# The second layer norm of both layers: statistics split over two engines, and overlapped with the odd projection in layer 0

**Profiler page.** The page is one execution under the profiler, slowest core; times in us unless marked ns, Lnnn a source line. Parts: engine busy times, 40 slices in busy tenths (PEclk is TensorE's granted clock), DMA queues, the critical chain, the costliest instruction groups (busy, mean ns, idle before and its releaser), DMA issues. The chain is left out here.

```text
span 2226.0 us, 52149 instructions
## 1 busy us (share of the span) xinstructions
PE 2016.2 (91%) x20968; PEld 1318.1 (59%) x20968; DVE 980.8 (44%) x1949; ACT 421.4 (19%) x866; POOL 506.7 (23%) x701
## 2 busy tenths in 40 slices
PE   9999999959999997699998988899899599999990
PEld 5666654437777775466555555666444377777770
DVE  2433133452222222669767778344434522222227
ACT  2223221110000000201225545333311100000000
POOL 0000000015555554011010000011000055555550
PEclk9999999969999999699999999899999699999995
DMA  5111215259989984511030001555062499888934
GB/s 161 49 39 29 94 40 229 102 198 335 353 270 302 321 277 102 201 37 34 19 123 7 7 6 34 222 213 211 2 245 105 177 332 333 278 277 279 367 75 176
DMA packets 147042, 370.56 MB, mean 166 GB/s; under 512 B 13169, under 2 KB 72705, under 8 KB 144881
## 3 DMA queue, kind: packets, MB, share of 16 engines
q1 hardware_dynamic: 111568, 284.48, 34.1%
q0 software_dynamic: 32080, 80.02, 14.0%
q10 hardware_dynamic: 3280, 4.45, 0.5%
HBM read 318.54 MB, written 50.38 MB: 166 GB/s over the span
## 5 line engine op out<-in xcount | busy, mean ns | idle before, releaser
L336 PE MATMUL PS<-xT,W 128*128 128x352 f32 x960 | 285.2, 459 | 0.8 <-DMA xT<-in_xT 0.5
L922 POOL DMA_INDIRECT acc<-yst,idxy x150 | 242.0, 1613 | 128.7 <-POOL idxy L919 117.2
L1014 DVE STREAM_TRANSPOSE yst<-yst 128x256 f32<-128x256 f32 x150 | 66.9, 446 | 410.7 <-PE PS L950 404.7
L336 PEld LDWEIGHTS PS<-xT,W 128*128 128x128 f32 x960 | 182.2, 190 | 103.0 <-issue 1.8
L532 PE MATMUL PS<-wo,yT 128*128 128x512 f32 x512 | 234.5, 606 | 0.8 <-ACT zG L347 0.8
L950 PE MATMUL PS<-xT,yst 128*32 128x256 f32 x3648 | 212.3, 384 | 4.2 <-DVE yst L1014 3.2
L961 PE MATMUL PS<-w,yst 128*32 128x256 f32 x3360 | 203.4, 379 | 1.9 <-DVE yst L1029 1.9
L1155 PE MATMUL PS<-xT,W 128*128 128x352 f32 (+1 forms) x672 | 201.3, 462 | 1.2 <-ACT xT L1111 1.2
L896 POOL DMA_INDIRECT yst<-xm,idx x154 | 154.4, 1003 | 123.4 <-POOL idx L893 120.9
L995 ACT ACTIVATE yst<-PS 128x128 f32<-128x128 f32 x150 | 41.6, 277 | 734.2 <-PE PS L950 734.2
L950 PEld LDWEIGHTS PS<-xT,yst 128*32 128x32 f32 x3648 | 143.9, 111 | 60.7 <-issue 8.4
(11 more groups left out here) (387 smaller groups left out, 2336.4 us busy)
## 6 DMA issues: line engine op xcount, KB each, us to landing
xT<-in_w_exp_in SPq DMA_DIRECT2D x24, 2048.0 KB, 16.0
w<-in_w_exp_out SPq DMA_DIRECT2D x22, 2048.0 KB, 16.6
yT<-in_w_exp_in SPq DMA_DIRECT2D x20, 2048.0 KB, 13.7
wo<-in_w_exp_in SPq DMA_DIRECT2D x20, 2048.0 KB
xrn<-in_w_exp_out SPq DMA_DIRECT2D x10, 2048.0 KB, 16.3
W<-in_w_in_even SPq DMA_DIRECT2D x20, 512.0 KB, 4.0
xm<-xrn SPq DMA_DIRECT2D x18, 512.0 KB, 2.7
acc<-xrn SPq DMA_DIRECT2D x18, 512.0 KB, 3.9
```

Of the source, the lines that this page charges most:

```text
L336: ins = nc.tensor.matmul(PS[:, n % 5, 0:CW], W5[:, p, k, :], xT[:, k, c * CW:(c + 1) * CW], start=(k == 0), stop=(k == KD - 1))
L922: pool.indirect_dma_start(out=y, out_offset=bass.IndirectOffsetOnAxis(ap=idxy[:, slot:slot + 1].bitcast(U32), axis=0), in_=ysb[slot], in_o ...
L1014: nc.vector.transpose(xtb[:, :, :].rearrange("p k t -> p (k t)"), gx[n]).then_inc(sem(u + "xtb"), 1)
```

**Starting point.**

| What | Value |
|---|---|
| Time, median of 3 runs | 2230.89 us (2230.19 to 2231.59) |
| Profiled execution, its own time | 2227.82 us |
| Its span in the trace | 2226.0 us |
| Mean granted TensorE clock | 0.949 of full speed |
| TensorE matmul busy | 2016.2 us, 91% |
| VectorE busy | 980.8 us, 44% |
| ScalarE busy | 421.4 us, 19% |
| Join of layer 0 | about 880 to 928 us of the span |
| Odd projection | about 928 to 1133 us |
| Join of layer 1 | about 2178 us to the end |

**Reference program.**

```python
D_MODEL, SEQ, DEC_BATCH, DEC_SEQ = 1024, 1024, 8, 4   # 1024 + 32 tokens
DEPTH, D_C, Q_RANK, KV_RANK = 2, 512, 384, 256
ALPHA = (2 * DEPTH) ** 0.25

def layer_norm(x, g, b, eps=1e-5):
    xf = x.astype(jnp.float32)
    mu = xf.mean(-1, keepdims=True)
    var = jnp.square(xf - mu).mean(-1, keepdims=True)
    return ((xf - mu) * lax.rsqrt(var + eps) * g + b).astype(x.dtype)

def odd_mixer(x, ..., w_in, ...):
    z = x @ w_in                               # the odd projection
    glu_a, glu_b, q_a, kv_a, k_pe = jnp.split(z, [...], axis=-1)
    u_c, new_buf_c = causal_dwconv(glu_a * jax.nn.sigmoid(glu_b), buf_c, conv_c_w, conv_c_b)
    ...                                        # conv branch and latent attention, then @ w_out

# each layer l: 0 has the even mixer, 1 has the odd one
x = layer_norm(ALPHA * x + mixer_l(x), ln_mix_g[l], ln_mix_b[l])
x = layer_norm(ALPHA * x + moe(x), ln_ffn_g[l], ln_ffn_b[l])   # this line ends in the "join"
```

**Patch.** The statistics of some tiles move to ScalarE, which takes a sum and a sum of squared differences with two passes over the tile. VectorE keeps the statistics of tiles 0, 2, 4, 6 and 8 in layer 0, and of tiles 0, 3 and 6 in layer 1; it still makes both passes that apply the norm, for all tiles. In layer 0 the first two blocks of the odd projection are run chunk by chunk: a chunk starts when the three tiles more that it needs are in `xT`, and the transposes of later tiles are put between half chunks of four matmuls. The transposes use PSUM banks 6 and 7. The tiles lie in other buffers (`wo` and `yT`), the small loads for the odd mixer are issued ahead of the stores of the tiles, and two waits for those stores are added in the odd mixer.

```diff
--- before.py
+++ after.py
@@ -241,7 +241,9 @@
             held = w2s[:, 1, 0, :]
             w1 = [xT[:, :, 0:2 * F_EXP], yT[:, :, 0:2 * F_EXP], wo]
             w2 = [w2s[:, 0, :, :], w2s[:, 1, :, :], xrn[:, 0:4, :]]
-            tok = [xres[:, n, :] for n in range(3)] + [wo[:, n, :] for n in range(NT - 3)]
+            yflat = yT[:, :, :].rearrange("p k t -> p (k t)")
+            tok = [wo[:, n, :] for n in range(3)] + [yflat[:, 2 * TOKP + n * D:2 * TOKP + (n + 1) * D] for n in range(NT - 3)]
+            lnst = sb("lnst", [P, NT, 4])
             ex1, ex2 = (yst[:, n, :, :].rearrange("p a b -> p (a b)") for n in (1, 2))
             gx = [ex1[:, 256 * n:256 * (n + 1)] for n in range(2)]
             xtb = ex1[:, 512:768].rearrange("p (k t) -> p k t", t=GR)
@@ -516,10 +518,10 @@
             sp.sem_inc(sem("m_kept"), 1)
             load_ln(sp, "ln_ffn", l)
 
-        def pe_transpose(src):
+        def pe_transpose(src, bank=4):
 
             for k in range(KD):
-                ins = nc.tensor.transpose(PS[:, 4 + k // 4, k % 4 * P:k % 4 * P + P], src[:, k * P:(k + 1) * P], ident)
+                ins = nc.tensor.transpose(PS[:, bank + k // 4, k % 4 * P:k % 4 * P + P], src[:, k * P:(k + 1) * P], ident)
             ins.then_inc(sem("n_tp"), 1)
 
         def mix_bank(t):
@@ -1065,6 +1067,8 @@
             src = w_in[:, :, col:col + width] if col is not None else io["w_kpe"].rearrange("(k p) n -> p k n", p=P)
             sp.dma_start(W4[:, m % 4, :, 0:width], src).then_inc(sem(f"in_w_{m % 4}"), 16)
 
+        BY_VECTOR = [(0, 2, 4, 6, 8), (0, 3, 6)]
+
         def row_sem(t):
 
             return f"j_in{t - 3}" if 3 <= t < 6 else f"n_in_x{t % 3}"
@@ -1089,18 +1093,39 @@
             if l == 0:
                 for m in range(4):
                     load_w4(sp, m)
+                load_odd(sp)
             for t in range(NT):
                 sp.wait_ge(sem("n_ln"), 18 * l + 9 + t + 1)
                 sp.dma_start(out[rows(t), :], tok[t]).then_inc(sem(f"n_out{t % 3}"), 16)
             for s in range(3):
                 sp.wait_ge(sem(f"n_out{s}"), 16 + 144 * l + 144)
 
-        def pe_ffn(pe, l):
-            if l == 0:
-                for t in range(NT):
-                    pe.wait_ge(sem("n_ln"), 9 + t + 1)
-                    pe.wait_ge(sem("n_tpo"), 1 + 9 + t)
-                    pe_transpose(tok[t])
+        def pe_join(pe):
+
+            def turn(t):
+                pe.wait_ge(sem("n_ln"), 9 + t + 1)
+                pe.wait_ge(sem("n_tpo"), 1 + 9 + t)
+                pe_transpose(tok[t], 6)
+
+            def half(m, c, h):
+                if h == 0:
+                    pe.wait_ge(sem("n_tpo"), 1 + 9 + 3 * (c + 1))
+                    pe.wait_ge(sem(f"in_w_{m}"), 64 + 16)
+                for k in range(4 * h, 4 * h + 4):
+                    ins = nc.tensor.matmul(PS[:, 3 * m + c, 0:CW], W4[:, m, k, :], xT[:, k, c * CW:(c + 1) * CW], start=(k == 0), stop=(k == KD - 1))
+                if h:
+                    ins.then_inc(sem("o_mm"), 1)
+
+            pe.sem_inc(sem("o_mm"), 9)
+            for t in range(3):
+                turn(t)
+            pe.wait_ge(sem("m_lg"), 1 + NT)
+            pe.wait_ge(sem("r_table"), 4)
+            for c, between in enumerate(((None, 3, 4, 5), (6, 7, 8, None), (None, None, None, None))):
+                for n, t in enumerate(between):
+                    half(n // 2, c, n % 2)
+                    if t is not None:
+                        turn(t)
 
         def act_ffn(act, A, l):
             AC = nc.scalar.activation
@@ -1108,45 +1133,85 @@
             def channel_major(t):
                 act.wait_ge(sem("n_tp"), 9 + t + 1)
                 part(act)
-                AC(xT[:, :, rows(t)], PS[:, 4:6, :].rearrange("p a (b c) -> p (a b) c", c=P), ACT.Copy).then_inc(sem("n_tpo"), 1)
-
+                AC(xT[:, :, rows(t)], PS[:, 6:8, :].rearrange("p a (b c) -> p (a b) c", c=P), ACT.Copy).then_inc(sem("n_tpo"), 1)
+
+            def measure(t):
+                act.wait_ge(sem(row_sem(t)), row_count(t, l))
+                part(act)
+                A(AC(sx[:, :], tok[t], ACT.Copy, accum_out=lnst[:, t, 0:1]))
+                A(AC(lnst[:, t, 1:2], lnst[:, t, 0:1], ACT.Copy, scale=-1.0 / D))
+                A(AC(sx[:, :], tok[t], ACT.Square, bias=lnst[:, t, 1:2], accum_out=lnst[:, t, 2:3]))
+                AC(lnst[:, t, 3:4], lnst[:, t, 2:3], ACT.Sqrt, scale=1.0 / D, bias=epsc[:, 1:2]).then_inc(sem("n_sd"), 1)
+
+            def spread(t):
+                act.wait_ge(sem("n_var"), 18 * l + 9 + t + 1)
+                AC(lnst[:, t, 3:4], mv[:, 1:2], ACT.Sqrt, bias=epsc[:, 1:2]).then_inc(sem("n_sd"), 1)
+
+            A(AC(sd[:, :], epsc[:, 0:1], ACT.Sqrt))
+            turned = 0
             for t in range(NT):
-                root(act, 18 * l + 9 + t, 1)
-                if l == 0 and t >= 1:
-                    channel_major(t - 1)
+                if t in BY_VECTOR[l]:
+                    spread(t)
+                else:
+                    measure(t)
+                if l == 0 and t >= 2:
+                    channel_major(turned)
+                    turned += 1
             if l == 0:
-                channel_major(NT - 1)
+                for t in range(turned, NT):
+                    channel_major(t)
 
         def dve_ffn(dve, D, l):
             n0 = 18 * l + 9
 
-            dve.wait_ge(sem("n_in_w"), 64 * l + 64)
-            for t in range(NT):
+            def measure(t):
                 dve.wait_ge(sem(row_sem(t)), row_count(t, l))
                 part(dve)
                 moments(dve, D, tok[t])
-                dve.wait_ge(sem("n_var"), n0 + t + 1)
-                D(nc.vector.scalar_tensor_tensor(tok[t], tok[t], mv[:, 0:1], lng, ALU.subtract, ALU.mult))
-                dve.wait_ge(sem("n_sd"), n0 + t + 1)
-                D(nc.vector.reciprocal(rstd[:, :], sd[:, :]))
+
+            def normalise(t):
+                if t in BY_VECTOR[l]:
+                    dve.wait_ge(sem("n_var"), n0 + t + 1)
+                    D(nc.vector.scalar_tensor_tensor(tok[t], tok[t], mv[:, 0:1], lng, ALU.subtract, ALU.mult))
+                    dve.wait_ge(sem("n_sd"), n0 + t + 1)
+                else:
+                    dve.wait_ge(sem("n_sd"), n0 + t + 1)
+                    part(dve)
+                    D(nc.vector.scalar_tensor_tensor(tok[t], tok[t], lnst[:, t, 1:2], lng, ALU.add, ALU.mult))
+                D(nc.vector.reciprocal(rstd[:, :], lnst[:, t, 3:4]))
                 nc.vector.scalar_tensor_tensor(tok[t], tok[t], rstd[:, :], lnb, ALU.mult, ALU.add).then_inc(sem("n_ln"), 1)
 
-
-
-
-        def sp_odd(sp):
+            dve.wait_ge(sem("n_in_w"), 64 * l + 64)
+            own, done = BY_VECTOR[l], 0
+            for n, t in enumerate(own):
+                if t > done:
+                    dve.sem_inc(sem("n_var"), t - done)
+                measure(t)
+                for u in range(done, t + 1):
+                    normalise(u)
+                done = t + 1
+            if done < NT:
+                dve.sem_inc(sem("n_var"), NT - done)
+            for u in range(done, NT):
+                normalise(u)
+
+        def load_odd(sp):
             for dst, src in ((odp[:], io["od_pack"]), (gqk[:, 0:5], io["gqk"]), (cosq[:], io["cosq"]), (sinq[:], io["sinq"]),
                              (wuv[:], io["wuv"].rearrange("(k p) n -> p k n", p=P)), (pages[:], io["page_table"])):
                 sp.dma_start(dst, src).then_inc(sem("in_odd"), 16)
             for name, dst in (("wqp", wqp), ("wqs", wqs)):
                 sp.dma_start(dst[:], io[name].rearrange("(k p) n -> p k n", p=P)).then_inc(sem("in_attn_w"), 16)
+
+        def mm_count(n, c):
+
+            return 11 + (2 * c + n if n < 2 else 3 * n + c)
+
+        def sp_odd(sp):
             for m in range(4, len(BLOCKS)):
-                sp.wait_ge(sem("o_mm"), 10 + 3 * (BLOCKS[m - 4][0] + 1))
+                sp.wait_ge(sem("o_mm"), mm_count(BLOCKS[m - 4][0], NC - 1))
                 load_w4(sp, m)
 
         def pe_odd(pe):
-            pe.sem_inc(sem("o_mm"), 9)
-            pe.wait_ge(sem("n_tpo"), 1 + 2 * NT)
 
             def chunks(slot, n0, m=P):
                 for c in range(NC):
@@ -1174,7 +1239,7 @@
                     nc.tensor.matmul(PS[:, 3 * (n % 2) + c, 0:CW], ones[c * QS:(c + 1) * QS, :], rms[c * QS:(c + 1) * QS, kind, :],
                                      start=True, stop=True).then_inc(sem("o_mm"), 1)
 
-            for m, (n, col, width) in enumerate(BLOCKS):
+            for m, (n, col, width) in enumerate(BLOCKS[2:], 2):
                 if n == 12:
                     squares(6, (0, 1, 2), 3)
                     squares(7, (3, 4), 5)
@@ -1210,11 +1275,13 @@
                 for p, dst, fn in ((0, zs, ACT.Sigmoid), (1, za, ACT.Copy)):
                     n = GLU_AT[g][p]
                     for c in range(NC):
-                        act.wait_ge(sem("o_mm"), 10 + 3 * n + c + 1)
```

(9 more changed lines are left out.)

**Forecast.** In layer 0 TensorE waits for VectorE's norm of nine tiles; in layer 1 VectorE alone sets the end. From 2230.9 us, minus 10.5 (layer 1) and 17 (layer 0), it predicted 2203 us, range 2196 to 2212.

**Outcome.** The kernel now needs 1.5% less time.

The changed kernel takes 2196.3 us (median; 2194.6 to 2200.43), the kernel before 2230.64 us (median of four executions): a ratio of 0.9847, 95% interval 0.9832 to 0.9861, so 31 to 37.5 us less. The profiled execution of after took 2196.68 us with a span of 2194.8 us and a mean granted TensorE clock of 0.957.

A forecast was written before the change was run, and what follows sets the result against it.

The forecast's parts named there:

- Layer 1, forecast 10.5 us: Layer 1's join: six tiles freed of 1.78 us of VectorE statistics each; ScalarE, about 3 us a tile, keeps up.
- Layer 0, forecast 17 us: Layer 0's join and first two projection blocks: both blocks end near 941 us instead of near 958, 17 us earlier.
- The sum: Layer 0: third tile in `xT` near 899 us, then 30 us of chunks, six transposes of 1 to 2 us, small waits.
- What TensorE gains at the start of the projection reaches the end of the stage.: Layer 0's projection: TensorE never idle, VectorE busy 150 of 210 us, so the gain at its start should last.
- "VectorE, freed of four statistics, is not what holds it.": Layer 0's first two projection blocks: VectorE, with four tiles' statistics removed, does not set when they end.
- The way to end slower (about 2236 us): Layer 0: TensorE stays at low clock through interleaved halves and some blocks beyond, doubling the 30 us; slower given 0.02.
- The 0.59 given for the old join: Layer 0's join in the kernel before: mean granted TensorE clock of 0.59, cited for the low-clock case.

**Why the prediction was right, and where its terms were off.**

The time came down by 34.3 us, from 2230.64 to 2196.3 us, and the forecast was 2203 us, within 2196 to 2212. That is 0.3 us inside the lower end, and two of the four timed executions lay below it (2195.92 and 2194.6 us): that the median fell inside the range is partly luck. The main cause is the overlap in layer 0: two blocks of the odd projection are worked off while later tiles are still being normed. With everything else kept and all transposes put ahead of the first chunk, the kernel took 2215.75 us, 19.5 us more; the third block then started 68.7 us behind the join's first statistics, where the changed kernel needs 53.4 us and the kernel before 74.3 us. These 15.3 us are the overlap's. The rest of the 19.5 us arose further on, where the profile has 1.0 us more just ahead of the attention and 4.0 us more behind its start, at a lower granted clock (last section). The other cause is layer 1: with its statistics back on VectorE the kernel took 2207.08 us, 10.8 us more.

- **Layer 1, forecast 10.5 us by six tiles freed of 1.78 us of statistics each.** Right. The join took 40.80 us before, 30.13 us after, 41.0 us with the statistics back on VectorE. ScalarE needed 2.97 us for the statistics of a tile, where about 3 us had been estimated, and VectorE did not wait for it in that layer.
- **Layer 0, forecast 17 us.** The mechanism was right, the size too small: the profiles show 20.7 to 20.9 us. The mis-sized term is the transposes between the half chunks. The sum had the first chunk near 899 us (it was 899.5), 30 us of chunks (measured 37.72 - 6.24 - 1.74 = 29.7) and the end of both blocks at 941 us, which leaves 12 us for the transposes of six tiles and the waits. Measured, the transposes were 6 x 1.04 = 6.24 us and TensorE's waits 1.74 us, and the end came at 937.2 us. A tile's transposes had been put at 1 to 2 us, and the end at 941 us is the upper figure for all six, close to the 1.97 us that they took in the old join at a granted clock of 0.50; packed between matmuls they ran at 1.00.
- **What TensorE gains at the start of the projection reaches the end of the stage.** Right: from the third block to the attention it was 210.4 us before and 210.6 us after.
- **"VectorE, freed of four statistics, is not what holds it."** Wrong as it stands for this program. With layer 0's statistics back on VectorE the kernel took 2203.55 us, 7.2 us more, and the third block started 5.5 us later. Most of that was ScalarE's program order: it copied the third tile only behind the square root of the fifth, and so behind VectorE's statistics of that tile. With those statistics on VectorE and the copies one tile earlier, the kernel took 2199.5 us, and the third block started 1.7 us later than in the changed kernel.
- **The way to end slower (about 2236 us), a low clock through the half chunks with transposes between them.** It did not come: the granted clock from the first chunk to the third block was 0.95 in the profile, 0.50 in the 15.7 us ahead of it. The 0.59 given for the old join was the mean of 870 to 930 us, which takes in the experts' end at 0.86; from the first statistics to the first chunk it was 0.50.

Layer 0's parts nearly add up, where they are read at the start of the third block: with the statistics split but no overlap it came 5.6 us earlier than before (68.7 against 74.3 us behind the first statistics), with the overlap but all statistics on VectorE 15.4 us (58.9), with both 20.9 us (53.4). The order of ScalarE's copies is part of the overlap's price: with the copies one tile earlier and all statistics on VectorE it came 19.2 us earlier (55.1), which leaves 1.7 us to the split. What the split with the earlier copies would give was not run. Read at the attention, the parts fall 2.1 us short (4.4 + 14.2 against 20.7 us), because both kernels with only one of them needed 1.0 us more just ahead of the attention, at a granted clock of 0.89 instead of 1.00.

Of the 34.3 us between the medians the profiles show 31.2 us. The other 3 us are not assigned to a part of the change. They lie in the scatter: the interval of the ratio reaches down to 31 us, and the profiled execution of before, 2227.82 us at a mean clock of 0.949, was itself 2.4 us under the fastest of the four timed ones. Seven more executions of the kernel before spread from 2227.34 us at 0.949 to 2233.03 us at 0.944, and the changed kernel's own from 2194.6 us at 0.959 to 2200.43 us at 0.951.

Putting the small loads of the odd mixer back behind the stores cost 0.9 us, within the scatter, so that part of the change explains nothing.

**What to carry to other kernels.**

Where a stage waits for a whole set of tiles and needs only a few of them to start, chunk it and put the producer's remaining work between half chunks; price that work at the clock of the packed engine and not at that of the old gaps (1.04 against 1.97 us here). Before moving work to another engine, read that engine's program order: here ScalarE's order tied the copy of the third tile to the statistics of the fifth, and with the statistics left on one engine, moving the copies up by a tile brought back 3.8 of the 5.5 us that undoing the split had cost. Where one engine sets the tail, look for time to take off that engine and check that the helper keeps pace: here the tail got shorter by 10.67 us, and six tiles' statistics of 1.78 us are 10.7 us.

**What the runs showed of the hardware.**

The granted clock can differ between kernels far behind the place that was changed, in the same instructions. In the 25 us behind the start of the attention it was 1.00 in the changed kernel, and 0.80 in the kernel with layer 0's statistics on VectorE and early copies. The rows are the busy time by stretch (us in the stretch, PE, PEld, DVE, ACT and POOL busy with counts, granted clock, DMA share, GB/s), first of the changed kernel, then of that one:

```profile
1147.80:1172.80 25.00, 19.99 (x120) 11.92 (x118) 22.80 (x65) 13.24 (x36) 0.00 (x0) 1.00 0.05 13
```

```profile
1149.37:1174.37 25.00, 22.45 (x102) 12.94 (x101) 21.70 (x62) 12.34 (x34) 0.00 (x0) 0.80 0.04 13
```

TensorE alternates there between short matmuls and waits for VectorE, and at the lower clock got 102 instead of 120 matmuls done. The kernel without the overlap had 0.80 there as well; both needed 4 us more than the changed kernel from there to layer 1's join. The kernel with layer 0's statistics on VectorE and the copies as they were had 0.93 and needed 2.0 us more.

The same three kernels had lost 1.0 us just ahead of that point, in the last 48 matmuls of one kind. In the timeline of the changed kernel:

```profile
1122.31 3.82 PE L1258 MATMUL PS<-qT,wqx 128*128 128x352 f32 x12 [2.00 <-DVE peT L1369]
...
1126.50 10.92 PE L1258 MATMUL PS<-qT,wqx 128*128 128x352 f32 x36 [0.37 <-DVE peT L1369]
...
1137.26 3.60 PE L1448 MATMUL PS<-ckvT,wuk 128*128 128x512 f32 x8
```

and of the kernel with layer 0's statistics on VectorE and early copies:

```profile
1122.83 16.16 PE L1258 MATMUL PS<-qT,wqx 128*128 128x352 f32 x48 [1.99 <-DVE peT L1369]
...
1138.82 3.60 PE L1448 MATMUL PS<-ckvT,wuk 128*128 128x512 f32 x8
```

From their start to the next kind of matmul it is 14.95 us at a granted clock of 1.00 against 15.99 us at 0.89. In both kernels TensorE had waited 2.0 us for VectorE just before.

The kernel before, the changed kernel and the two without a change in layer 0's join (layer 1's statistics on VectorE, small loads late) had 1.00 in the 25 us behind the attention's start; the three with a change in it had less. Why is open, and with one profile of each kernel it could be the execution and not the kernel: executions of one kernel differ in mean clock and time by as much. With layer 0's statistics on VectorE and early copies they ran from 2196.44 us at 0.957 to 2201.63 us at 0.951, and that profile is of the slowest. Differences of a few us between kernels like these are therefore better read from the stage that was changed than from the whole time.

An accumulating pass on ScalarE is followed by an instruction of its own that reads the sum (ACTIVATION_READ_ACCUMULATOR), 0.18 to 0.19 us each in the changed kernel's join of layer 1, two for each tile.
